# Five of the first layer's eleven feed-forward block pairs by seven quarter products, the next layer's state-space maps behind them, and their complex products by three real ones

**Trace summary.** How to read it: one execution, slowest core, us unless ns; L and a number is a source line. 1 busy time by engine, 2 the same in 40 slices (tenths; PEclk the granted TensorE clock), 3 DMA queues, 4 the chain that set the end, 5 groups by cost and what they waited for, 6 DMA issues and landing times.

```text
span 1522.4 us, 23041 instructions
## 1 busy us (share of the span) xinstructions
PE 1486.8 (98%) x8954; PEld 1221.0 (80%) x8954; DVE 1099.5 (72%) x1469; ACT 670.6 (44%) x1146; POOL 462.0 (30%) x254
## 2 busy tenths in 40 slices
PE   8999998999999999999999999999999999999998
PEld 3555897878878878887888888887787998998997
DVE  5999888768448997568432782586888995896794
ACT  4563258852452222232332413587435652453361
POOL 0000053544444454443544323444542120110010
PEclk9999999999999999999999999999999999999999
DMA  6568720142333244443437642102331333234223
GB/s 248 163 195 294 296 84 1 43 124 83 97 113 97 77 167 158 145 140 112 163 106 276 214 153 89 56 1 70 111 103 65 111 97 126 84 99 137 70 92 116
DMA packets 73499, 189.51 MB, mean 124 GB/s; under 512 B 23600, under 2 KB 32176, under 8 KB 69296
## 3 DMA queue, kind: packets, MB, share of 16 engines
q1 hardware_dynamic: 41952, 145.18, 28.3%
q10 hardware_dynamic: 31440, 42.87, 8.7%
HBM read 155.52 MB, written 32.51 MB: 124 GB/s over the span
## 4 chain that ended last, share of the span: by engine, by line
PE 67%; DVE 17%; DVEq 5%; ACT 4%; issue 3%; DMA 1%; POOLq 1%; POOL 1%; SPq 0%; ACTq 0%
PE ps L2146 20%; PE ps L2148 20%; PE ps L2147 20%; PE ps L2295 2%; DVE wl L1999 2%; DVE work L1382 1%; ACT prob L1148 1%; PE ps L2201 1%; PE ps L2272 1%; DVEq L1562 1%; DVEq L1509 1%; PE ps L2240 1%; DVE wsum L1990 1%; PE ps L2286 1%; PE ps L2459 1%
## 5 line engine op out<-in xcount | busy, mean ns | idle before, releaser
L632 POOL TENSOR_TENSOR wl<-stage,wh 128x1024 fp32r<-128x1024 f32 x138 | 356.7, 2591 | 645.2 <-ACT wh L730 456.2
L730 ACT ACTIVATE wh<-stage 128x1024 fp32r<-128x1024 f32 (+2 forms) x178 | 181.0, 1023 | 221.9 <-PE ps L2148 103.4
L2146 PE MATMUL ps<-XH,wh 128*128 128x256 f32 x616 | 174.8, 284 | 3.7 <-DVE wl L1999 2.8
L2148 PE MATMUL ps<-XH,wl 128*128 128x256 f32 x616 | 173.8, 282 | 0.0
L2147 PE MATMUL ps<-XLr,wh 128*128 128x256 f32 x528 | 148.5, 281 | 0.0
L2146 PE MATMUL ps<-xg2h,wh 128*128 128x512 f32 x352 | 140.3, 399 | 0.0
L2148 PE MATMUL ps<-xg2h,wl 128*128 128x512 f32 x352 | 139.2, 396 | 0.0
L2147 PE MATMUL ps<-xg2l,wh 128*128 128x512 f32 x352 | 139.2, 396 | 0.0
L2146 PEld LDWEIGHTS ps<-XH,wh 128*128 128x128 f32 x616 | 116.8, 190 | 5.2 <-DVE wl L1999 3.2
L2148 PEld LDWEIGHTS ps<-XH,wl 128*128 128x128 f32 x616 | 116.8, 190 | 0.0
L2201 PE MATMUL ps<-X,slabs 128*128 128x512 f32 x224 | 100.7, 604 | 7.2 <-DMA X<-in_xT 5.8
(11 more groups left out here) (346 smaller groups left out, 3748.0 us busy)
## 6 DMA issues: line engine op xcount, KB each, us to landing
stage<-in_stream SPq DMA_DIRECT2D x178, 512.0 KB, 3.4
stage_more<-in_stream SPq DMA_DIRECT2D x34, 512.0 KB, 3.8
CPTR<-ctd_scr ACTq DMA_DIRECT2D x6, 1664.0 KB, 8.2
slabs<-in_stream SPq DMA_DIRECT2D x17, 512.0 KB, 5.5
InT<-in_scr ACTq DMA_DIRECT2D x6, 1024.0 KB, 6.1
ctd_scr<-CPp SPq DMA_DIRECT2D x4, 1152.0 KB, 7.8
ctd_scr<-CPp ACTq DMA_DIRECT2D x4, 1152.0 KB, 6.6
in_scr<-BPI SPq DMA_DIRECT2D x4, 1024.0 KB, 5.0
```

Source lines behind the costliest of these rows:

```text
L632: pool.tensor_tensor(wl[:, s, :], stage[:, (n - RAW) % STAGES, :], wh[:, s, :].bitcast(F32), ALU.subtract).then_inc(wl_ready, 1)
L730: return act.activation(o, i, ACT.Copy, **kw)
L2146: pe.matmul(o, wt[0], x[0], start=start, stop=False, skip_group_check=onto)
L2148: return pe.matmul(o, wt[1], x[0], start=False, stop=stop, skip_group_check=onto)
```

**Timings so far.**

| what | value |
|---|---|
| median of three runs | 1522.54 us |
| the profiled execution's own time | 1524.58 us |
| span of the profile | 1522.4 us |
| TensorE busy | 1486.8 us, 98% |
| VectorE busy | 1099.5 us, 72% |
| ScalarE / GpSimd busy | 670.6 us, 44% / 462.0 us, 30% |
| VectorE busy in 413-500, 500-600, 600-700, 700-800 us | 57.28, 84.17, 61.89, 50.99 us |
| VectorE, one plain block's four operations | 691, 686, 766, 885 ns |
| TensorE's waits from 380 to 870 us | 1.7 us and 1.5 us, both on VectorE |

**Computes.**

```python
for l in range(2):                        # 512 tokens, width 1024
    xn = rmsnorm(x, norm1_g[l])
    cq, ckv, k_rope, u, gate_a, gate_b = split(xn @ w_in[l])
    a = attention(cq, ckv, k_rope) @ w_attn_up[l]
    # state space: per group of 16 channels a diagonal complex state of 64, both directions
    #   lam_bar = exp(lam * dt); s_t = lam_bar * s_(t-1) + b_bar @ u_t; y = Re(C s) + d * u
    z = gelu(s5_bidirectional(u)) @ w_glu[l]
    b = z[..., :1024] * sigmoid(z[..., 1024:])
    x = x + (sigmoid(gate_a) * a + sigmoid(gate_b) * b) @ w_o[l]
    h = rmsnorm(x, norm2_g[l])
    x = x + (silu(h @ w_ffn_gate[l]) * (h @ w_ffn_up[l])) @ w_ffn_down[l]   # 2816 = 22 blocks of 128
```

**Patch.** The first ten blocks of the first layer's feed-forward are made as five pairs by seven products, with the functions that the last layer used (they now take the layer); their inputs are the quarters with gain but without the norm's factor, and the factor is multiplied in behind the down product. During these pairs no maps are made. Behind them come the down product of the ten blocks (the head), twelve plain blocks, and their down product. The slots of the preparation are now one behind each down tile and one behind each half of a block, 40 of them; the four maps begin at slots 11, 16, 22 and 32, and the last has buffers of its own in the space of the gates. The complex products of the maps use three real multiplications with sums of the factors made once. The layout of the weights in the host's stream follows, and SyncE and GpSimd serve the pairs in both layers.

```diff
-HALVES = ((0, 11), (11, 11))
-S_HALF = (S_FFN, S_FFN + 3 * 11)
-S_DOWN = (S_FFN + 2 * 11, S_HALF[1] + 2 * 11)
-HB = 11
+FAST_PAIRS = 5
+HEADB, HB = 2 * FAST_PAIRS, FB - 2 * FAST_PAIRS
+S_HEAD = S_FFN
+S_HALF = S_HEAD + HEADB
+S_DOWN = S_HALF + 2 * HB
 RAW = S_GATE + 10
-PREP_AT = tuple(10 + 5 * b for b in range(BLOCKS))
+TURNS_AT = 9
+PREP_AT = (11, 16, 22, KT + 2 * HB)
 
 
...
-PARTS = ((0, 4), (4, 4), (8, 3))
+PARTS = ((0, FAST_PAIRS), (FAST_PAIRS, 4), (FAST_PAIRS + 4, 4), (FAST_PAIRS + 8, 3))
+OPENS = (0, 2 * FAST_PAIRS)
+FASTQ = 2 * sum(c for _, c in PARTS)
...
+def hid_count(pair):
+    return pair + 1 + (HB if pair >= FAST_PAIRS else 0)
 
 
...
+        BPI_late = nc.alloc_sbuf_tensor_at("BPI_late", [P, 2, C8, P], F32, offset=gates_at)
+        CPp_late = nc.alloc_sbuf_tensor_at("CPp_late", [P, CPN], F32, offset=gates_at + 8192)
+        work_late = nc.alloc_sbuf_tensor_at("work_late", [P, 2, C8 * NPW * GCH], F32, offset=gates_at + 8192 + 9216)
+
+        def late(l, b):
+            return l and b == BLOCKS - 1
+
         def input_map_of(l, b):
-            return BPI[l][b % len(BPI[l])]
+            return BPI_late if late(l, b) else BPI[l][b % len(BPI[l])]
+
+        def output_map_of(l, b):
+            return CPp_late if late(l, b) else CPp[l]
+
+        def work_of(l, b):
+            return work_late if late(l, b) else work[l]
 
...
+                tt(BBs[l][:], BB[l][:, 0, :, 0:GCH], BB[l][:, 1, :, 0:GCH], ADD)
                 cp(BB[l][:, :, :, GCH:], BB[l][:, :, :, 0:GCH])
                 dve.drain()
 
...
             def input_powers(l, b, part):
                 cols = slice(C8 * b, C8 * b + C8)
                 o = [input_map_of(l, b)[:, r].rearrange("p c (s g) -> p c s g", g=GCH) for r in range(2)]
                 ahead = len(BPI[l])
-                t = [work[l][:, r, 0:C8 * P].rearrange("p (c s g) -> p c s g", s=CHUNK, g=GCH) for r in range(2)]
+                t = work_of(l, b)[:, 0, 0:C8 * P].rearrange("p (c s g) -> p c s g", s=CHUNK, g=GCH)
                 a = [BB[l][:, r, cols, None, 0:GCH].broadcast_to(sh) for r in range(2)]
+                both = BBs[l][:, cols, None, :].broadcast_to(sh)
                 w = [pwi[l][:, r, cols, :, None].broadcast_to(sh) for r in range(2)]
+                wsum = pws[l][:, cols, :, None].broadcast_to(sh)
                 if part == 0:
-                    if b >= ahead:
+                    if b >= ahead and not late(l, b):
                         dve.wait_ge(in_stored[(b - ahead) % 2], 16 * (2 * l + (b - ahead) // 2 + 1))
                     elif l and b == 0:
                         dve.wait_ge(tr_stored, 32 * l + 32)
-                    tt(o[0], a[0], w[0], MUL)
+                    tt(t, both, w[0], MUL)
+                    tt(o[0], a[1], wsum, MUL)
                     tt(o[1], a[0], w[1], MUL)
-                    tt(t[0], a[1], w[1], MUL)
-                    tt(t[1], a[1], w[0], MUL)
                 else:
-                    tt(o[0], o[0], t[0], SUB)
-                    tt(o[1], o[1], t[1], ADD).then_inc(bpi_ready, 1)
+                    tt(o[0], t, o[0], SUB)
+                    tt(o[1], t, o[1], ADD).then_inc(bpi_ready, 1)
                 dve.drain()
 
...
             def output_powers(l, b, part):
                 cols = slice(C8 * b, C8 * b + C8)
-                CP = maps_of(CPp[l])
+                CP = maps_of(output_map_of(l, b))
                 sh = [P, C8, NPW, GCH]
                 o = [CP[:, r].rearrange("p c (s g) -> p c s g", g=GCH) for r in range(2)]
                 w = [pwc[l][:, r, cols, :, None].broadcast_to(sh) for r in range(2)]
                 a = [Call[l][:, b, r, :].rearrange("p (c g) -> p c g", g=GCH)[:, :, None, :].broadcast_to(sh)
                      for r in range(2)]
-                t = [work[l][:, r, :].rearrange("p (c s g) -> p c s g", s=NPW, g=GCH) for r in range(2)]
+                both = Cs[l][:].rearrange("p (c g) -> p c g", g=GCH)[:, :, None, :].broadcast_to(sh)
+                wsum = pwcs[l][:, cols, :, None].broadcast_to(sh)
+                t = [work_of(l, b)[:, r, :].rearrange("p (c s g) -> p c s g", s=NPW, g=GCH) for r in range(2)]
                 if part == 0:
                     if b == 0:
                         dve.wait_ge(call_loaded, 16 * l + 16)
-                    tt(t[0], a[1], w[1], MUL)
-                    tt(t[1], a[1], w[0], MUL)
+                    tt(Cs[l][:], Call[l][:, b, 0, :], Call[l][:, b, 1, :], ADD)
+                    tt(t[1], a[1], wsum, MUL)
+                    dve.drain()
+                    tt(t[0], both, w[0], MUL)
                 else:
-                    if b:
+                    if b and not late(l, b):
                         dve.wait_ge(k_ps, BLOCKS * l + b)
                         dve.wait_ge(cp_stored, 16 * (BLOCKS * l + b))
-                    tt(o[0], a[0], w[0], MUL)
                     tt(o[1], a[0], w[1], MUL)
+                    c0, c1 = (CP[:, r].rearrange("p c q -> p (c q)") for r in range(2))
+                    tt(c0, work_of(l, b)[:, 0, :], work_of(l, b)[:, 1, :], SUB)
                     dve.drain()
-                    c0, c1 = (CP[:, r].rearrange("p c q -> p (c q)") for r in range(2))
-                    tt(c0, c0, work[l][:, 0, :], SUB)
-                    stt(c1, c1, -1.0, work[l][:, 1, :], MUL, SUB).then_inc(cp_ready, 1)
+                    stt(c1, c1, -1.0, work_of(l, b)[:, 0, :], MUL, SUB).then_inc(cp_ready, 1)
                 dve.drain()
 
...
+                fast_head(l)
                 if l + 1 < DEPTH:
+                    fast_pairs(l, 0)
+                    for m in range(KT):
+                        dve.wait_ge(xh_ready, KT + m + 1)
+                        stt(xg2l[:, m, :], X[:, m, :], gcol[:, GCOLS * l + KT + m:GCOLS * l + KT + m + 1],
+                            xg2h[:, m, :].bitcast(F32), MUL, SUB)
                     dve.drain()
+                    for m in range(KT):
+                        if HEADB * (m + 1) % 8:
+                            tiles_done += 1
+                            dve.wait_ge(down_done, tiles_done)
+                        else:
+                            dve.wait_ge(slab_done, RING + SLABS * l + S_HEAD + HEADB * (m + 1) // 8)
+                        tt(act1[:, m % 2, :], ps[:, m % 2, :], RS[:], MUL).then_inc(x_part, 1)
+                        dve.drain()
+                        tt(X[:, m, :], X[:, m, :], act1[:, m % 2, :], ADD)
+                        prepare(l + 1, m)
+                    dve.drain()
+                    for k in range(HB):
+                        b = k % 2
+                        at = FAST_PAIRS + k + 1
+                        dve.wait_ge(slab_done, RING + SLABS * l + S_HALF + 2 * k + 1)
+                        tt(act1[:, b, :], ps[:, 4 + 2 * b, :], RS[:], MUL).then_inc(gn_ready, 1)
+                        prepare(l + 1, KT + 2 * k)
+                        dve.wait_ge(slab_done, RING + SLABS * l + S_HALF + 2 * k + 2)
+                        tt(act2[:], ps[:, 5 + 2 * b, :], RS[:], MUL).then_inc(ffn_free, 1)
+                        dve.drain()
+                        dve.wait_ge(silu_ready, at)
+                        tt(hid[:, b, :], act1[:, b, :], act2[:], MUL).then_inc(hid_ready, 1)
+                        dve.drain()
+                        dve.wait_ge(hidh_ready, at)
+                        tt(hidl[:, k, :], hid[:, b, :], hidh[:, k, :].bitcast(F32), SUB).then_inc(hidl_ready, 1)
+                        prepare(l + 1, KT + 2 * k + 1)
+                    for m in range(KT):
+                        if HB * (m + 1) % 8:
+                            tiles_done += 1
+                            dve.wait_ge(down_done, tiles_done)
+                        else:
+                            dve.wait_ge(slab_done, RING + SLABS * l + S_DOWN + HB * (m + 1) // 8)
+                        tt(X[:, m, :], X[:, m, :], ps[:, m % 2, :], ADD).then_inc(x_ready, 1)
+                        normed_x(l + 1, m)
+                        summed_x(l + 1, m)
+                        prepare(l + 1, KT + 2 * HB + m)
                 else:
+                    for h in range(1, len(PARTS)):
+                        fast_pairs(l, h)
+                        fast_down(h)
             dve.drain()
...
+                    if l and g == 0:
+                        dve.wait_ge(in_stored[(BLOCKS - 1) % 2], 16 * BLOCKS)
+                        dve.wait_ge(cp_stored, 16 * 2 * BLOCKS)
...
+                fast_pairs(l, l)
...
+                    def head_down(m, ks):
+                        for k in ks:
+                            q = HEADB * m + k
+                            if q % 8 == 0:
+                                ready(S_HEAD + q // 8)
+                            if m == 0:
+                                pe.wait_ge(hidl_ready, hid_count(k // 2))
+                            last = products(ps[:, m % 2, :], weight(l, S_HEAD + q // 8, q % 8 * P, P),
+                                            hid_of(0, k), k == 0, k == HEADB - 1)
```

(224 more changed lines are left out.)

775 lines of the change are left out of this document (314 added, 461 removed).

**Predicted.** TensorE was taken to bound the kernel, with slack on VectorE. 1522.5 - 13.7 (pairs) + 4.5 (opening) + 2.5 (new waits) - 0.5 (layer one's preparation) = 1515.3 us, range 1508 to 1524.

**After the run.** Slower: a run takes 1.9% more time than it did.

The changed kernel takes 1551.01 us (median of six, 1548.99 to 1556.82) against 1522.98 us of the kernel before on the same chip: ratio 1.0191, 95% interval 1.017 to 1.0212. It is slower by about 28 us; 1515.3 us was forecast.

What follows compares the result with a forecast made beforehand.

Steps and rivals of the forecast that it cites:

- TensorE bounds the stretch, and five pairs save 13.7 us of products: First layer's feed-forward: a pair falls from 22.4 to 19.66 us; five pairs give back 13.7 us, all on TensorE's path.
- The opening costs 4.5 us: Start of layer one's pairs: charged 4.5 us, from the last layer's 78.6 us of matmuls filling about 84 us.
- The maps fit behind the pairs and cost 2.5 us of waits: Behind the fast pairs: about 223 us of VectorE work meet 257 us, so it fits; 2.5 us of new waits.
- The other side: Crowded stretch: in-order VectorE with two buffers lags some 16 us on TensorE's path, about 1529 us; slower given chance 0.1.
- Three real products are worth 0.5 us in the first layer and 14 us of VectorE in the other: Maps: one operation fewer in each of eight, about 14 us of VectorE; layer one's own preparation gains perhaps 0.5 us.

**Why the prediction was wrong.**

**The main cause.** The change took 14 us of products off TensorE and put VectorE's map steps on TensorE's path. With all arithmetic of the last layer's maps replaced by fills, the changed kernel took 1531.6 us instead of 1551.0, about 20 us less, while the same edit to the kernel before did not make it faster (1524.9 us against 1523.6). 18.8 us of it lie in the twelve plain blocks behind the pairs. With one more multiplication in each map the changed kernel took 1558.9 us. What is left is the entry into the pairs and the way out of them: with the fills in both kernels the change is still 6.7 us slower, not 13.7 us faster.

**Point by point:**

- *TensorE bounds the stretch, and five pairs save 13.7 us of products.* The arithmetic holds: 840 matmuls of 256 columns at 0.117 us and 1104 of 512 at 0.233 us are 355.9 us, against 369.6 us for 1584 of 512 before. The stretch became 28.0 us longer all the same.
- *The opening costs 4.5 us.* Mis-sized. The first layer's ten half-pairs, the last corner left out, took 108.2 us (411.7 to 519.9) where 828 matmuls at the steady rate are 96.9: 11.3 us more. It could have been read before: the last layer's first matmul of this kind starts at 1167.9 us and its down product at 1253.9, 86.0 us for 660 matmuls worth 77.2, so 8.8 us over; I had taken the start at about 1171 us, some 3 us late, which left about 84 us, and charged 4.5 of the 5.4 us that this was over.
- *The head behind the pairs.* This had no term of its own, and cost: it took 69.1 us (519.9 to 589.0) where its products at the steady rate are 57.4, so 11.7 us more. TensorE was idle 9.2 us between 519 and 589 us, 5.8 us of it for the remainder of the last pair's hidden blocks, which the first down tile needs, and 2.6 us for a rescaling on VectorE. With the last pair's steps moved later the kernel was not faster, 1558.5 us. The same order together with the fills shows why: VectorE makes eight remainders in a row (9.55 us) before it reads a down tile, and TensorE waits 7.1 us for that instead. Opening and head, 23.0 us over the steady rate together, are of the size of the 20.4 us that the change lacks with the fills in both kernels (6.7 us slower instead of 13.7 faster); no run took either of them away.
- *The maps fit behind the pairs and cost 2.5 us of waits.* This is the step that failed. The sum of the work was about right: behind the pairs VectorE is busy 206.8 us (519 to 826 us) where I forecast 223, and that is 67% of the 307 us that this took. But room in the sum is not room in the order. A map step now stands between the halves of one block. VectorE delivers the block late (it read one at 677.3 us that TensorE had finished by 670.0), ScalarE copies a transposed map only behind rounding that block, TensorE waits for the copy before the next transpose. Between 589 and 755 us TensorE stood idle for 15.7 us in a stretch in which, from 660 us on, VectorE itself was busy only 52 of 95 us. 14.8 us of this were waits for maps where 2.5 were charged, and with the low clock behind them the map steps cost about 20 us.
- *The clock.* Behind the pairs it was not in the sum. Between 411 and 826 us the granted clock is 0.97, between 413 and 800 us before 1.00. It is at half, 1.2 GHz, for 27.2 us in six pieces, and TensorE is busy in 23.7 of them, so an estimate is 12 us of full speed lost. In this stretch each of the six begins within a wait of TensorE or just behind one, as from 648.5 and from 679.2 us (0.73 from 644 to 654 us, 0.70 from 676 to 684). Two of the shorter waits, 1.8 and 1.6 us, brought none. In the kernel with fills and the other order the clock is 1.00 from 620 to 807 us, where TensorE does not wait, and falls at its waits of 7.1 and 2.8 us before that. The Trainium skill, page "TensorE: Matmul & The Clock Gate", section "Part 1: The HAM clock gate (the "warmup" mystery)", says that a hardware monitor sets the clock by how busy the engine has recently been; the trace agrees, with three drops between 629 and 740 us, each within a wait.
- *The account.* -13.7 us of products and +25.7 us of idle TensorE (29.0 against 3.25) leave 16 us of the 28.0: about 12 for the clock, the rest not taken apart. Against the forecast the kernel was 35.7 us late: about 17.5 for the map steps (20 where 2.5 were charged), 6.8 for the opening and 11.7 for the head come to 36.
- *The other side.* A lag of VectorE of 16 us, 1529 us, was named as the strongest way to be slower. The mechanism was right, and its size was about 20 us with the clock; with the opening and the head added the time became 1551 us.
- *Three real products are worth 0.5 us in the first layer and 14 us of VectorE in the other.* Alone in the kernel before they took 20 us from VectorE and made it 3 to 4 us slower, 1527.5 us. In the change the stretch starts 1.7 us earlier than before, and putting the fourth multiplication back costs 8 us by the medians and 5.5 us in the traced stretch, since VectorE is on the path there.

What stays open: why the three real products alone bring a low clock near 882 us (0.51 for 7 us) and 3 us more behind the first feed-forward; and what the clock alone costs, since no run took the drops away and left the waits. The fills show that the length of VectorE's steps is needed for the waits, not that it suffices. A wider spacing of the map steps with all arithmetic kept was not tried, nor ScalarE's copy of a map placed ahead of the rounding of the block.

**What to carry to other kernels.**

When side work is moved into fewer or shorter slots of a stretch that another engine bounds, look at the longest piece of it between two hand-overs and at who waits in order behind it, not at the sum of busy time: 67% busy was enough here to idle TensorE for 15.7 us. A saving of a few per cent on the bounding engine can be worth less than the entry and the exit of the new scheme (13.7 us against 23.0 here); read both, with their true start and end, from a place where the scheme already runs. And an idle TensorE can be paid twice, once as the wait and again as the low clock behind it: here 25.7 us more idle time and an estimated 12 us for the clock.

**What the runs showed of the hardware that was not expected.**

Behind the pairs, VectorE's large operations on maps take 1.2 to 1.4 us or 3.2 to 3.5 us each (two lie between, 1.59 and 2.68 us), and every long one runs beside GpSimd's subtraction of the weights. Some short ones overlap one as well. The changed kernel, GpSimd and then VectorE, from 712 us:

```profile
712.47 5.86 POOL L693 TENSOR_TENSOR wl<-stage,wh 128x1024 fp32r<-128x1024 f32 x2 [12.20 <-ACT wh L793]
```

```profile
712.60 3.47 DVE L1635 TENSOR_TENSOR CPp<-Call,pwc 128x1152 f32<-128x1152 f32 x1
716.00 3.54 DVE L1637 TENSOR_TENSOR CPp<-work 128x1152 f32<-128x1152 f32 x1
719.61 1.36 DVE L1639 SCALAR_TENSOR_TENSOR CPp<-CPp,work 128x1152 f32<-128x1152 f32 x1
```

The two operations that begin while GpSimd works (until 718.3 us) take 3.5 us each, the next one, of the same size, 1.36. At 673 to 677 us, with GpSimd idle, all three took 1.35 us. The Trainium skill, page "SBUF — State Buffer", section "SBUF: two separate sides", says that VectorE with two inputs from SBUF and a GpSimd operation that reads it exclude each other on a shared port pair, for the whole of an instruction. The trace agrees in that the long ones stand beside GpSimd's. Two such meetings, 4.3 us, are in the map step ahead of the wait of 4.40 us that ends at 724.3 us. So a step's length here depends on where GpSimd's work falls, which its count of operations doesn't tell. No run moved GpSimd's work, so this is read from the trace alone.

A second point: in the kernel before, both edits that took work from VectorE (20 and 78 us) have a trace with the clock at 0.51 for 7 us near 882 us, which the trace of the kernel before doesn't have, though TensorE's only wait between 870 and 890 us is 1.1 and 0.7 us long there, and 0.7 us in the kernel before.
